# Step sizes of the Mamba mixer moved from the start into the first heads' stage, and the second product of B and C moved back

**Profiler page.** How to read it: one execution, slowest core, us unless ns; L and a number is a source line. 1 busy time by engine, 2 the same in 40 slices (tenths; PEclk the granted TensorE clock), 3 DMA queues, 4 the chain that set the end, 5 groups by cost and what they waited for, 6 DMA issues and landing times.

```text
span 1004.0 us, 18036 instructions
## 1 busy us (share of the span) xinstructions
PE 935.8 (93%) x7286; PEld 890.2 (89%) x7286; DVE 571.6 (57%) x1273; ACT 540.1 (54%) x926; POOL 571.2 (57%) x280
## 2 busy tenths in 40 slices
PE   4779999997978899999999989999999999999996
PEld 3779999996768699999999978878899999999995
DVE  6868778657756346666652268853316656666111
ACT  5336565654453457666655553355544576666432
POOL 3000000255445378888878774756567988888881
PEclk9879999998989899999999999999999999999999
DMA  9333423333323156565555954544435655655531
GB/s 302 115 110 101 127 84 96 113 93 103 103 84 103 66 163 212 173 195 183 163 184 159 215 137 116 128 124 128 116 103 190 203 172 188 202 174 181 178 104 42
DMA packets 169426, 143.88 MB, mean 143 GB/s; under 512 B 15232, under 2 KB 167040, under 8 KB 169344
## 3 DMA queue, kind: packets, MB, share of 16 engines
q1 hardware_dynamic: 167840, 140.41, 45.7%
q10 hardware_dynamic: 1504, 2.33, 0.7%
HBM read 141.68 MB, written 1.05 MB: 142 GB/s over the span
## 4 chain that ended last, share of the span: by engine, by line
PE 73%; DVE 15%; ACT 7%; issue 3%; DMA 0%; POOL 0%; ACTq 0%; DVEq 0%; SPq 0%
PE bank L1085 72%; ACT w_high L1342 2%; ACT L1342 2%; DVE w_low L1609 2%; DVE hg_k L1672 1%; DVE XL L1615 1%; DVE sco L1888 1%; DVE ACC L1609 1%; DVE H L1615 1%; DVE qT L1609 1%; DVE bank L1609 0%; DVE max L1886 0%; DVE m_Y L1615 0%; DVE m_MT L1615 0%; DVE m_dt L1615 0%
## 5 line engine op out<-in xcount | busy, mean ns | idle before, releaser
L2098 POOL TENSOR_TENSOR w_low<-w_raw,w_high 128x1024 fp32r<-128x1024 f32 (+2 forms) x236 | 546.6, 2339 | 365.9 <-ACT w_high L1342 365.7
L1085 PE MATMUL bank<-XH,w_high 128*128 128x256 f32 (+3 forms) x1480 | 440.0, 297 | 11.3 <-ACT XH L1342 9.1
L1085 PE MATMUL bank<-XH,w_low 128*128 128x256 f32 (+3 forms) x1480 | 424.2, 287 | 2.9 <-DVE w_low L1609 2.9
L1085 PE MATMUL bank<-XL,w_high 128*128 128x256 f32 (+3 forms) x1480 | 424.3, 287 | 2.1 <-DVE XL L1615 2.0
L1342 ACT ACTIVATE w_high<-w_raw 128x1024 fp32r<-128x1024 f32 (+4 forms) x274 | 266.7, 1015 | 95.1 <-PE bank L1085 93.6
L1085 PEld LDWEIGHTS bank<-XH,w_high 128*128 128x128 f32 (+1 forms) x1480 | 282.3, 191 | 24.3 <-ACT w_high L1342 9.4
L1085 PEld LDWEIGHTS bank<-XL,w_high 128*128 128x128 f32 (+1 forms) x1480 | 282.0, 191 | 5.5 <-DVE XL L1615 4.1
L1085 PEld LDWEIGHTS bank<-XH,w_low 128*128 128x128 f32 (+1 forms) x1480 | 282.2, 191 | 3.8 <-DVE w_low L1609 3.2
L1615 DVE SCALAR_TENSOR_TENSOR ff_cv<-bank,vec,ff_cv 128x256 f32<-128x256 f32 (+2 forms) x176 | 85.0, 483 | 42.1 <-ACT ff_cv L1342 38.6
L1085 PE MATMUL bank<-AH,w_high 128*128 128x256 f32 x352 | 100.0, 284 | 1.4 <-DVE bank L1609 1.4
L1085 PE MATMUL bank<-AH,w_low 128*128 128x256 f32 x352 | 99.6, 283 | 0.0
(11 more groups left out here) (273 smaller groups left out, 1329.5 us busy)
## 6 DMA issues: line engine op xcount, KB each, us to landing
w_raw<-in_w_in SPq DMA_DIRECT2D x26, 1024.0 KB, 5.2
w_raw<-in_ffn_w_up SPq DMA_DIRECT2D x22, 1024.0 KB, 5.1
w_raw<-in_w_up SPq DMA_DIRECT2D x22, 1024.0 KB, 5.1
w_raw<-in_w_in SPq DMA_DIRECT2D x39, 512.0 KB, 5.1
w_raw<-in_w_out SPq DMA_DIRECT2D x8, 1024.0 KB, 4.9
w_raw<-in_ffn_w_down SPq DMA_DIRECT2D x8, 1024.0 KB, 5.0
w_raw<-in_w_down SPq DMA_DIRECT2D x8, 1024.0 KB, 5.2
w_raw<-in_w_o SPq DMA_DIRECT2D x4, 1024.0 KB, 5.1
```

The lines of the kernel that those rows point to most:

```text
L1085: return engine.matmul(o, lhsT, rhs, start=start, stop=stop, skip_group_check=True)
L2098: engine.tensor_tensor(w_low[n % NSPLIT][:, c], raw[n % NRAW][:, c], w_high[n % NSPLIT][:, c].bitcast(F), SUB).then_inc(S["low_pool"])
```

**Starting point.**

| | before |
|---|---|
| time, median of 3 runs | 1010.51 us (1004.94 to 1012.9) |
| the profiled execution | 1005.8 us, span 1004.0 us |
| granted TensorE clock, mean | 0.972 |
| PE busy | 935.8 us (93%) |
| DVE (VectorE) busy | 571.6 us (57%) |
| ACT (ScalarE) busy | 540.1 us (54%) |
| POOL (GpSimd) busy | 571.2 us (57%) |
| chain that ended last | PE 73%, DVE 15%, ACT 7% |

**Reference program.**

```
proj = rmsnorm(h, norm1_w) @ w_in          # q, f, i, g | z, xbc, dt
out_a = hgrn2_mixer(q, f, i, g, lb)        # 8 heads, chunked scan
# mamba2_mixer:
xbc = silu(causal_dwconv(xbc)); x, B, C = split(xbc)
dt  = softplus(dt_pre + dt_bias)           # (tokens, 16 heads)
a_cum = cumsum(dt * -exp(a_log))
cb  = C @ B^T                              # one product per group
y   = (cb * exp(a_cum_i - a_cum_j) * causal) @ (x * dt)
y   = groupnorm((y + d_skip * x) * silu(z))
h   = h + concat(out_a, y) @ w_out
h   = h + conv_glu_ffn(rmsnorm(h)); then the second block; final rmsnorm
```

**Patch.** The generator of the step sizes, `m2_dt`, starts behind the gates of the first pair instead of ahead of them, and nothing waits for it there any more. Its steps 0 to 4 and 7 and 8 come one every second turn, with the series (step 3) in three pieces of three instructions. Steps 5 (the turn by TensorE, in the bank `STAT`) and 6 (its copy by VectorE) come behind the mean of the last head. The first head's output no longer waits for step 6; the first product of B and C does. The second product comes eight turns after its inputs are there and the first is made, instead of two.

```diff
--- before.py
+++ after.py
@@ -430,33 +430,24 @@
             yield
 
     def m2_dt():
-        put("dt", 0)
-        yield
-        put("dt", 1)
-        yield
-        put("dt", 2)
-        yield
-        put("dt", 3)
-        for _ in range(4):
-            yield
-        put("dt", 4)
-        for _ in range(7):
+        for step in ((0,), (1,), (2,), (3, 0), (3, 1), (3, 2), (4,), (7,), (8,)):
+            put("dt", *step)
+            yield
+            yield
+        while ("head_mean", HEADS - 1) not in made:
             yield
         put("dt", 5)
         yield
+        yield
         put("dt", 6)
-        yield
-        put("dt", 7)
-        yield
-        put("dt", 8)
 
     def m2_scores():
-        while ("head_norm", HEADS - 1) not in made:
+        while ("head_norm", HEADS - 1) not in made or ("dt", 6) not in made:
             yield
         for g in range(2):
             while ("xbc_out", 8 + g) not in made or ("xbc_out", 10 + g) not in made:
                 yield
-            for _ in range(2):
+            for _ in range(2 + 6 * g):
                 yield
             put("cb", g)
             yield
@@ -591,8 +582,6 @@
     for k in range(KD):
         norm_tile("n1", k)
     run(1, hook=lambda: norm_finish("n1"))
-    dt_gen = m2_dt()
-    background.append(dt_gen)
     pairs = {}
     for p in range(4):
         run(1)
@@ -601,11 +590,13 @@
         run(1)
         background.append(q_silu(p))
         run(1)
-        finish(gates, dt_gen)
+        finish(gates)
         if p:
             finish(pairs[p - 1])
         pairs[p] = hg_pair(p)
         background.append(pairs[p])
+        if p == 0:
+            background.append(m2_dt())
         run(1)
         for j in range(2):
             put("g_silu", 2 * p + j)
@@ -690,7 +681,7 @@
         if kind == "head_mean":
             return {"mean_a": 1 + at[0] % 2}
         if kind == "dt":
-            return {"dt_v": (1, 3, 1, 9, 5, 0, 4, 1, 1)[at[0]], "dt_a": (2, 0, 0, 0, 1, 0, 0, 5, 1)[at[0]],
+            return {"dt_v": (1, 3, 1, 3, 5, 0, 4, 1, 1)[at[0]], "dt_a": (2, 0, 0, 0, 1, 0, 0, 5, 1)[at[0]],
                     "dt_p": int(at[0] == 5)}
         if kind == "a_turn":
             return {"turn_p": 1, "turn_a": int(at[3] == 1)}
@@ -1133,7 +1124,7 @@
                     mm(banks[b][:, 0:T], ones[:, 0:P], square_to(a[0], last), False, True).then_inc(S["sum"])
                 elif kind == "dt" and a[0] == 5:
                     x, e, s_, d = DT
-                    pe.wait_ge(*at("fin", "fin", "n1", back=1))
+                    pe.wait_ge(*at("mean_a", "head_mean", HEADS - 1, back=1))
                     for i, src in enumerate((d, e)):
                         pe.wait_ge(*at("dt_v", "dt", 4, back=1 - i))
                         for jt in range(3):
@@ -1191,7 +1182,7 @@
                         if h:
                             pe.wait_ge(*at("mean_a", "head_mean", h - 1, back=(h - 1) % 2))
                         else:
-                            pe.wait_ge(*at("dt_v", "dt", 6))
+                            pe.wait_ge(*at("fin", "fin", "n1", back=1))
                         pe.wait_ge(*at("head_a", "head_mask", h))
                         pe.wait_ge(*at("head_v", "head_mask", h, back=1))
                     mm(banks[STAT][:, oc], vtok[j][0:rows, s_ * P:(s_ + 1) * P], score[j][0:rows, oc], s_ == 0, False)
@@ -1211,7 +1202,7 @@
                     pe.wait_ge(*at("xout", "xbc_out", 8 + g))
                     pe.wait_ge(*at("xout", "xbc_out", 10 + g))
                     if g == 0:
-                        pe.wait_ge(*at("mean_a", "head_mean", HEADS - 1, back=1))
+                        pe.wait_ge(*at("dt_v", "dt", 6))
                     else:
                         pe.wait_ge(*at("cb_v", "cb", 0))
                     for jt, (c0, w, rows) in enumerate(BLOCKS):
@@ -1784,7 +1775,7 @@
                     stt(Z_[:, a[0] % 4, :], zth[:], 1.0, banks[bank_of[tile_of["z", a[0]]]][:, 0:T1], ADD, MUL
                         ).then_inc(S["zout"])
                 elif kind == "dt":
-                    dt_step(v, a[0], tt, ts, stt)
+                    dt_step(v, a[0], a[1] if len(a) > 1 else 0, tt, ts, stt)
                 elif kind == "cb":
                     g = a[0]
                     v.wait_ge(*at("cb_p", *stage))
@@ -1921,7 +1912,7 @@
                     v.wait_ge(*at("fin", "fin", "o"))
                     stt(H2[a[0]], H2[a[0]], vcol("g_final", a[0]), rstd[:, 0:T2], MUL, MUL).then_inc(S["final_v"])
 
-        def dt_step(v, step, tt, ts, stt):
+        def dt_step(v, step, piece, tt, ts, stt):
 
             engine = v.e
             x, e, s_, d = DT
@@ -1940,14 +1931,15 @@
                 v.wait_ge(*at("dt_v", "dt", 1))
                 tt(e[:], s_[:], s_[:], MUL).then_inc(S["dt_v"])
             elif step == 3:
-                terms = 9
-                v.wait_ge(*at("dt_v", "dt", 2))
-                ts(d[:], e[:], 2.0 / (2 * terms + 1), MUL).then_inc(S["dt_v"])
-                for n in range(terms - 1, 0, -1):
-                    v.wait_ge(*at("dt_v", "dt", 3, back=n))
-                    stt(d[:], d[:], 2.0 / (2 * n + 1), e[:], ADD, MUL).then_inc(S["dt_v"])
+                for n in range(9 - 3 * piece, 6 - 3 * piece, -1):
+                    if n == 9:
+                        v.wait_ge(*at("dt_v", "dt", 2))
+                        ts(d[:], e[:], 2.0 / (2 * n + 1), MUL).then_inc(S["dt_v"])
+                    else:
+                        v.wait_ge(*at("dt_v", "dt", 3, piece, back=n - 6 + 3 * piece))
+                        stt(d[:], d[:], 2.0 / (2 * n + 1), e[:], ADD, MUL).then_inc(S["dt_v"])
             elif step == 4:
-                v.wait_ge(*at("dt_v", "dt", 3))
+                v.wait_ge(*at("dt_v", "dt", 3, 2))
                 stt(d[:], d[:], 2.0, s_[:], ADD, MUL).then_inc(S["dt_v"])
                 v.wait_ge(*at("dt_v", "dt", 4, back=4))
                 stt(d[:], x[:], 0.0, d[:], MAX, ADD).then_inc(S["dt_v"])
```

**Forecast.** The prediction took VectorE to set the pace at the start and TensorE to bound everything later. Its terms were 10 - 3 + 4 = 11 us, taking 1010.5 to about 999.5 us, range 992 to 1008.

**After the run.** The edit saved 0.5% of the run time.

| | before | after |
|---|---|---|
| time, median of 20 runs | 1012.04 us (1004.75 to 1013.05) | 1005.04 us (997.87 to 1010.25) |
| ratio of times | | 0.995, 95% interval 0.9932 to 0.9967 |
| the profiled execution | 1005.8 us, span 1004.0 us | 997.87 us, span 996.1 us |
| granted TensorE clock in it, mean | 0.972 | 0.977 |
| PE / DVE / ACT / POOL busy, us | 935.8 / 571.6 / 540.1 / 571.2 | 933.4 / 572.5 / 539.8 / 571.1 |

The ratio is a gain of 0.5%, about 5 us (3.3 to 6.9 us by its interval; the two medians lie 7.0 us apart). Executions of one and the same kernel differ by about 1%, and the longer ones have the lower mean clock (the changed kernel: 997.87 us at 0.977, 1010.25 us at 0.961); the two profiled executions are both among the shortest of their kernels and lie 7.9 us apart.

What follows compares the result with a forecast made beforehand.

Steps and rivals of the forecast that it cites:

- The start: Before the first head: step sizes leave VectorE's chain, so the first head starts 8 to 12 us sooner, likeliest 10.
- The give-back: Between first head and second pair's gates: about 10 us of VectorE work returns, some 9 us free; 3 us lost.
- Behind the last head: End of the last head: eight turns carry B and C's second product past the 4.5 us wait; 4 us won.
- the later transposes: End of the last head: transposes of the step sizes now wait for the last mean, costing some tenths.
- That the gain lasts to the end: After the last head: everything later is bound by TensorE, so the gain of 11 us should last.

**Why the prediction had the right stages and the wrong size.**

It forecast 999.5 us, a gain of 11 us as 10 from the start, less 3 given back beside the heads, plus 4 behind the last head. Measured was a ratio of 0.995 (0.9932 to 0.9967), about 5 us, inside the range of 992 to 1008 us but less than half of the gain that was forecast.

**Main cause of the outcome: the change takes 10.5 us out of the start and gives more than half of it back beside the first heads, because the same VectorE work there delays TensorE, which has no free time.** The first head's keys moved from 56.31 to 45.77 us; the second pair's reciprocal moved only from 79.40 to 74.54. With the pieces moved behind the fourth pair's gates, the first pairs kept all 10.4 us. With the same instructions on 8 tokens instead of 272 (5.0 us of VectorE's work less) they kept 9.4 us, and the kernel took 0.9875 (0.9851 to 0.9899) of the time of before.

**The start (forecast 8 to 12 us, likeliest 10): right.** The first head's keys came 10.5 us sooner. The step sizes had stood in VectorE's queue ahead of the read of f, and TensorE had waited for banks.

**The give-back (forecast 3 us): the step that failed.** The prediction counted some 9 us of idle VectorE time from 62 to 90 us as room for the pieces and charged only what would delay an eviction. But an idle microsecond helps only if no wanted result stands behind the piece. In VectorE's queue two pieces (2.7 us), a weight split and the read of f came ahead of the copy of the first head's state; TensorE had written that state by 58.96 us, the copy ran at 64.14 us, and TensorE stood 2.9 us for it. The Trainium skill, "TensorE: Matmul & The Clock Gate", section "Architectural detail: the array is 16× 32×32, not 1× 128×128", calls VectorE's queue strict FIFO; the trace agrees, since the copy ran only behind the piece that ended at 63.86 us. In place of the 3 us the measured loss was 5.6 us in the profiled execution. Spreading the pieces is not shown to help: with eight turns between them instead of two, 8.7 us were lost by the fourth pair in the one execution traced, 4.0 of them at a clock of 1.00, and the timed ratio of 0.9924 (0.9897 to 0.9952) does not differ clearly from that of the change. Taking work away did help: six instructions less (2.7 us) brought the second pair forward by 2.3 us, counted from the first head's keys, and the 5.0 us less on 8 tokens by 3.8 us. So a microsecond of pieces cost less than a microsecond, but more than half of one.

**What the prediction left out: the clock behind a wait.** After the 2.9 us in which TensorE stood, its granted clock was 0.50 (the level of 1.2 GHz) from 68 to 72 us, and the stretch from 62 to 75 us had a mean of 0.74 instead of 0.92. How long that lasts is not the program's to say: in a second kernel that is the same up to the last head, the half clock behind the same wait lasted until past 80 us, and the loss was 9.7 us instead of 5.6. So the traces' gain of 7.9 us is that of one execution of 997.87 us, where the median is 1005.04, and the timed gain of 5 us is over better and worse ones. How the missing 3 us divide was not measured, since the clock also falls where nothing was changed: near 600 us it was 0.50 to 0.72 over 20 us in five of the eight traced executions, which cost them 5.2 to 6.7 us, and neither in the trace of before nor in that of the changed kernel.

**Behind the last head (forecast 4 us): right in kind, too large.** The wait of 4.5 us for the copy of the first product became two waits of 2.0 and 1.9 us on other tiles, and the next tile's read came 3.0 us sooner. The wait of 2.0 us is a new price: the first product now waits for the copy of the turned step sizes, which stands behind a tile of z and a norm in VectorE's queue, and the prediction had put the later transposes at some tenths. The later product alone, put into the kernel before, won the same 3.0 us there, but 0.5 us of it was left 75 us further on and 1.4 us after 153 us, and its timed ratio was 0.9995 (0.9971 to 1.0019). With the moved step sizes but without the later product nothing was won there, and the timed ratio was 0.9965 (0.9939 to 0.999). What this part is worth in time stays open between nothing and 3 us.

**That the gain lasts to the end: right in the two traces.** 7.9 us at the tile behind the last head (237.21 to 229.32), 7.9 us between the two spans.

**What to carry to other kernels.**

Work moved off a chain into a stage where the other engine is always busy is not hidden by the mean idle share of its engine: look what stands behind it in the in-order queue, and count more than half of it as a cost unless a stretch is found where nothing behind it is awaited (here 10 us of pieces cost 5.6 us at best). Compare a milestone at the end of each stage in both traces (here the keys of the first head and the next pairs' reciprocals); it shows at once where a gain is given back. Where a wait pulls the clock down, one execution does not give the price: here it was 5.6 us in one and 9.7 in another for the same instructions, and a half clock in unchanged code far behind moved whole spans by 5 us and more.

**What the runs showed of the hardware.**

A small-looking wait cost a half clock of very different length. After 2.9 and 2.8 us of waiting, in two programs that are the same up to there, the matmuls per 4 us were 19 in both from 68 to 72 us, then 30 and 19 from 72 to 76 us; in the second the clock was 0.50 until 80 us although TensorE was busy 4.00 of every 4 us. With the step sizes beside the fourth pair, the clock was 0.50 over 20 us, from 190 to 210 us, while TensorE was busy 18.65 us of them.

VectorE's instructions on two SBUF inputs can stand behind GpSimd's: beside GpSimd's weight splits (two from 184.55 us on, 4.98 us in all) the longest instruction of the series took 2.50 us, where the median is 0.43, and six took 6.84 us (instead of 2.7). The Trainium skill, "SBUF — State Buffer", section "SBUF: two separate sides", says that such a VectorE instruction and one of GpSimd take a shared pair of ports in turn, each for the whole of its length; the 2.50 us, about the 2.49 us of one such split (4.98 / 2), agree with it:

```profile
184.55 4.98 POOL L2090 TENSOR_TENSOR w_low<-w_raw,w_high 128x1024 fp32r<-128x1024 f32 x2 [165.79 <-ACT w_high L1333]
...
L1606 DVE SCALAR_TENSOR_TENSOR m_dt<-m_dt,m_dt x10: 422/428/2499, 181.4 to 192.9; 16x272 f32<-16x272 f32 x10
```

(The last line gives the shortest, median and longest of ten in ns.) Earlier, where VectorE does the low parts of the splits itself, GpSimd is idle and nothing of the kind is seen (0.43 us at most for each in the changed kernel).
